# Up projection of a two-layer decoder trunk by seven half products, with the residual parked in DRAM

## The diff under test

Seven half products for 41 of 44 pairs.

The weight pair (two tiles, each split by input channels into halves of 8 chunks) is a 2 x 2 matrix, and so are the rows (halves of channels by alternate quarters of the columns). Seven products of 8 chunks and 2 quarters of 269 columns (261 in layer 1) take the place of eight. VectorE makes four sums of weights of each pair, GpSimd (and once VectorE) the sums of rows once a layer, ScalarE copies product P1 from one pair of banks to another as the start of P2, and takes two snapshots; VectorE adds them to a third pair of banks. The taps then run over the whole row from SBUF, in two halves of 1,072 (1,040) columns. The SBUF for this is that of `h`: before the feed-forward part `h` goes to DRAM, four groups of 8 of w_down are copied to stages by ScalarE and added in DRAM by accumulating DMAs, and before the last group (of 12) `h` is read back. The first three pairs stay as they were, but for two more columns in bands 1 and 2. The core of the diff:

```diff
-FGS = (7, 7, 7, 7, 8, 8)
-FST = (0, 7, 14, 21, 28, 36)
+FGS = (8, 8, 8, 8, 12)
+FST = (0, 8, 16, 24, 32)
+SGS = (8, 8, 8, 8, 8, 4)
+SST = (0, 8, 16, 24, 32, 40)
+PLAIN = 3
...
+        def runs():
+            cut = [FST[q] + 2 for q in range(1, len(FGS))]
+            return [(range(a, z), q) for q, (a, z) in enumerate(zip([PLAIN] + cut, cut + [FC]))]
+        def cycles(js):
+            js = list(js)
+            return list(zip(js + [None], [None] + js, [None, None] + js[:-1]))
...
+            def quarter(l, j, name, out, lhs, rhs, first):
+                for c in range(2):
+                    for k in range(8):
+                        ins = e.matmul(out[:, c, 0:wq(l)], lhsT=lhs[:, 128 * k:128 * k + 128], rhs=rhs(c)[:, k, :], start=first and k == 0, stop=k == 7, skip_group_check=not first)
+                ins.then_inc(*filled.up(l, name, j))
+            def seven(l, js, filler):
+                A, B, E, ws, turn = {}, {}, {}, {}, [0]
+                def next_pair():
+                    turn[0] += 1
+                    return (0, 4, 6)[(turn[0] - 1) % 3]
+                def P1(j):
+                    ws[j] = [next(number) for _ in range(2)]
+                    A[j] = pair_of_banks((l, "A", j), next_pair())
+                    B[j] = pair_of_banks((l, "B", j), 2)
+                    weights(ws[j][0])
+                    w = wb_t[:, ws[j][0] % NWB, 0:1024]
+                    quarter(l, j, "P1", A[j], w, lambda c: x_quad(l, 0, c, 0), True)
+                def P7(j):
+                    E[j] = pair_of_banks((l, "E", j), next_pair())
+                    p.wait_ge(*v_wsum.at(l, j, 3))
+                    p.wait_ge(*v_quad.at(l, "T3"))
+                    p.wait_ge(*g_sum.at(l, "T3"))
+                    quarter(l, j, "P7", E[j], wb_t[:, ws[j][1] % NWB, 0:1024], lambda c: x_quad(l, 0, c, 1), True)
+                def P6(j):
+                    p.wait_ge(*a_quad.at(l, "seed", j))
+                    p.wait_ge(*v_wsum.at(l, j, 2))
+                    p.wait_ge(*g_sum.at(l, "T", 2, 1))
+                    quarter(l, j, "P6", A[j], wsum(j, 1), lambda c: xsum(l, 1, c), False)
+                def P2(j):
+                    p.wait_ge(*v_wsum.at(l, j, 4))
+                    quarter(l, j, "P2", B[j], wb_t[:, ws[j][0] % NWB, 1024:2048], lambda c: x_quad(l, 8, c, 0), False)
+                    filled.note("w", ws[j][0])
+                def P5(j):
+                    p.wait_ge(*a_quad.at(l, "snap2", j))
+                    p.wait_ge(*v_wsum.at(l, j, 1))
+                    quarter(l, j, "P5", A[j], wsum(j, 0), lambda c: xsum(l, 0, c), False)
+                def P3(j):
+                    p.wait_ge(*a_quad.at(l, "snap4", j))
+                    p.wait_ge(*v_wsum.at(l, j, 4))
+                    quarter(l, j, "P3", A[j], wsum(j, 2), lambda c: x_quad(l, 8, c, 1), False)
+                def P4(j):
+                    p.wait_ge(*v_quad.at(l, "C22", j))
+                    p.wait_ge(*g_sum.at(l, "T", 3, 1))
+                    weights(ws[j][1])
+                    quarter(l, j, "P4", E[j], wb_t[:, ws[j][1] % NWB, 1024:2048], lambda c: xsum(l, 2, c), False)
+                    filled.note("w", ws[j][1])
+                for cur, prev, _ in cycles(js):
+                    if cur is not None:
+                        P1(cur)
+                    else:
+                        banks.n = next_pair()
+                        filler()
+                    if prev is not None:
+                        P3(prev)
+                    if cur is not None:
+                        P6(cur)
+                    if prev is not None:
+                        P4(prev)
+                    if cur is not None:
+                        P2(cur)
+                        P5(cur)
+                        P7(cur)
...
+            def down_last(l):
+                q, ws, outs = len(FGS) - 1, {}, {}
+                nk = FGS[q]
+                def part(m, b, ks):
+                    lo, hi = fb(l, b)
+                    key = (l, "down", q, m, b)
+                    if b == 0 and ks[0] == 0:
+                        ws[m] = next(number)
+                    w = weights(ws[m])
+                    if ks[0] == 0:
+                        outs[key] = bank(key)
+                        p.wait_ge(*v_act.at(l, FST[q] + nk - 2))
+                    if ks[-1] == nk - 1:
+                        p.wait_ge(*v_act.at(l, FC - 1))
+                    chain(outs[key][:, 0:hi - lo], ks, lambda k: w[:, 0, k, :], lambda k: CT[l][:, (FST[q] + k) % 16, lo:hi], ks[0] == 0, key if ks[-1] == nk - 1 else None)
+                    if b == 2 and ks[-1] == nk - 1:
+                        filled.note("w", ws[m])
+                for n, (m, b) in enumerate(DOWN_ORDER[0:6]):
+                    part(m, b, range(nk - 1))
+                    if n in (0, 1):
+                        yield
+                for m, b in DOWN_ORDER[0:6]:
+                    part(m, b, range(nk - 1, nk))
+                for m, b in DOWN_ORDER[6:]:
+                    part(m, b, range(nk))
             def ffn(l):
-                for q in range(len(FGS)):
-                    js = list(range(FST[q], FST[q] + FGS[q]))
-                    if q == 0:
-                        up(l, q, js[0:2])
-                        js = js[2:]
-                    for n, j in enumerate(js):
-                        up(l, q, [j])
-                        if 0 < q < len(FGS) - 1 and n == 1:
-                            down(l, q - 1)
-                down(l, len(FGS) - 2)
-                down(l, len(FGS) - 1)
+                up(l, [0, 1])
+                for j in range(2, PLAIN):
+                    up(l, [j])
+                for js, q in runs():
+                    todo = down(l, q) if q < len(FGS) - 1 else down_last(l)
+                    def filler():
+                        next(todo)
+                        next(todo)
+                    seven(l, js, filler)
+                    for _ in todo:
+                        pass
...
+            def copied_quad(l, name, j, out, bank):
+                e.activation(out=out, in_=bank, func=AF.Identity).then_inc(*a_quad.up(l, name, j))
+            def seed(l, j):
+                a.wait_ge(*filled.at(l, "P1", j))
+                copied_quad(l, "seed", j, banks_of(l, "B", j), banks_of(l, "A", j))
+            def snap_2(l, j):
+                a.wait_ge(*filled.at(l, "P6", j))
+                if j - 2 >= PLAIN:
+                    a.wait_ge(*v_quad.at(l, "C21", j - 2))
+                copied_quad(l, "snap2", j, snap2(l, j), banks_of(l, "A", j))
+            def snap_4(l, j):
+                a.wait_ge(*filled.at(l, "P5", j))
+                if j - 1 >= PLAIN:
+                    a.wait_ge(*v_quad.at(l, "C22", j - 1))
+                copied_quad(l, "snap4", j, snap4(l), banks_of(l, "A", j))
+            def upper(l, j, side):
+                a.wait_ge(*filled.at(l, "P3" if side else "P2", j))
+                if j - 2 >= PLAIN:
+                    a.wait_ge(*v_tap.at(l, j - 2, "state"))
+                copied_quad(l, ("C11", "C12")[side], j, quad(l, j, 0, side), banks_of(l, "BA"[side], j))
+                quad_freed(l, "BA"[side], j, a_quad)
+            def tap_row(l, j, i):
+                n = W - fb(l, 0)[0]
+                if i == 0:
+                    a.wait_ge(*a_quad.at(l, "C11", j))
+                    a.wait_ge(*a_quad.at(l, "C12", j))
+                    a.wait_ge(*(v_act.at(l, j - 2) if j - 2 >= PLAIN else v_act.at(l, PLAIN - 1, 2)))
+                else:
+                    a.wait_ge(*v_quad.at(l, "C21", j))
+                    a.wait_ge(*v_quad.at(l, "C22", j))
+                    a.wait_ge(*(v_act.at(l, j - 1) if j - 1 >= PLAIN else v_act.at(l, PLAIN - 1, 2)))
+                e.activation(out=row_acc(j, i)[:, 0:n], in_=up_row(l, j, i)[:, 4:4 + n], func=AF.Identity, scale=cs("ffw", (l * FC + j) * 6 + 3 * i + 2)).then_inc(*a_tap.up(l, j, i))
+            def silu_row(l, j):
+                n = W - fb(l, 0)[0]
+                a.wait_ge(*v_tap.at(l, j, 0, "sample"))
+                e.activation(out=row_acc(j, 0)[:, 0:n], in_=row_acc(j, 0)[:, 0:n], func=AF.Silu).then_inc(*a_gate.up(l, "ffn", j))
+            def staged(l, q, m, b):
+                lo, hi = fb(l, b)
+                key = (l, "down", q, m, b)
+                a.wait_ge(*filled.at(*key))
+                if staged_before[q, m]:
+                    a.wait_ge(*s_acc[slot_of[q, m]].at(l, *staged_before[q, m]))
+                e.activation(out=stg(slot_of[q, m], ROW)[:, lo - fb(l, 0)[0]:hi - fb(l, 0)[0]], in_=bank_of(key)[:, 0:hi - lo], func=AF.Identity).then_inc(*a_down.up(*key))
+                banks.freed(key, a_down)
...
+            def weight_sums(l, j, only=(1, 3, 2, 4)):
+                i0, i1 = (TILE_OF["w_up", l * 2 * FC + a * FC + j] for a in range(2))
+                a11, a12 = wb_t[:, i0 % NWB, 0:1024], wb_t[:, i0 % NWB, 1024:2048]
+                a21, a22 = wb_t[:, i1 % NWB, 0:1024], wb_t[:, i1 % NWB, 1024:2048]
```

(225 more changed lines are left out.)

118 lines of the change are left out of this document (82 added, 36 removed).

## The computation

```python
# two layers; D = 2048, D_FF = 5632, all in (tokens, channels)
h = h + concat([y_pool, y_conformer, y_shortconv]) @ w_out
hn = rmsnorm(h, norm_ffn)
up = hn @ w_up                                   # (tokens, 2*D_FF)
upc, new_ffn = causal_dwconv(st_ffn, up, ffn_conv)   # depthwise, width 3, state kept
h = h + (silu(upc[..., :D_FF]) * upc[..., D_FF:]) @ w_down
gate = sigmoid(rmsnorm(h, norm_ple) @ ple_gate)
h = h + (p_i @ ple_proj) * gate
```

## Where the time went without the edit

| | |
|---|---|
| time of the kernel before, median of 3 | 3056.12 us (3054.34 to 3200.7) |
| span of the profiled execution, slowest of 8 cores | 3053.6 us (cores 3041.0 to 3053.6) |
| TensorE busy | 2992.6 us (98%), 20,747 matmuls |
| VectorE, ScalarE, GpSimd busy | 1766.5 (58%), 863.8 (28%), 529.2 us (17%) |
| chain that ended last: TensorE | 93% (85% of the span in the line of all full products) |
| VectorE on the taps from PSUM | 610.2 us, 1056 instructions |
| VectorE on adding to the residual | 349.7 us, 672 instructions |
| DMA queue of the weights | 213.48 MB, 42% of 16 engines |
| mean granted TensorE clock | 0.995 of full |

### One profiled run, no edit

One profiled execution on the slowest core, in us unless ns is written; L12 is line 12 of the kernel. 1 busy time (PEld: TensorE's weight loads), 2 busy tenths in 40 slices (PEclk: granted clock), 3 DMA queues, 4 the chain that ended last, 5 costly groups with the idle time before them and its releaser, 6 DMA issues.

```text
span 3053.6 us, 57461 instructions; the slowest of 8 cores (3041.0 to 3053.6 us)
## 1 busy us (share of the span) xinstructions
PE 2992.6 (98%) x20747; PEld 1944.0 (64%) x20747; DVE 1766.5 (58%) x3719; ACT 863.8 (28%) x1692; POOL 529.2 (17%) x751
## 2 busy tenths in 40 slices
PE   7899999999999999999999999999999999999997
PEld 4566665666666666666666666666666666666664
DVE  3475437656565656646545753565656565665656
ACT  4132123212121213306541412231212131331465
POOL 0130141100000000006322302301010000001531
PEclk9999999999999999999999999999999999999998
DMA  8644625544444444453356357345444544444443
GB/s 193 141 78 85 107 49 100 97 76 75 76 76 76 76 76 72 73 82 65 62 103 131 61 92 112 66 84 98 74 81 75 83 80 78 70 78 79 70 70 126
DMA packets 122565, 263.19 MB, mean 86 GB/s; under 512 B 36272, under 2 KB 64432, under 8 KB 122288
## 3 DMA queue, kind: packets, MB, share of 16 engines
q0 software_dynamic: 74112, 213.48, 42.0%
q1 hardware_dynamic: 43152, 39.06, 4.8%
q10 hardware_dynamic: 5024, 6.98, 0.9%
HBM read 449.11 MB, written 15.97 MB: 152 GB/s over the span
## 4 chain that ended last, share of the span: by engine, by line
PE 93%; DVE 2%; DMA 2%; ACT 1%; issue 1%; SPq 0%; DVEq 0%; POOL 0%; ACTq 0%; POOLq 0%
PE ps L403 85%; PE ps L598 6%; PE ps L504 2%; DMA wb<-w_up 1%; DMA h<-xT 1%; DVE xa L1135 0%; DVE xb L1135 0%; DMA wb<-w_in 0%; DVE h L1229 0%; SPq L1468 0%; DMA xb<-U 0%; DVE U L1057 0%; ACT L724 0%; ACT U L780 0%; DVE h L1128 0%
## 5 line engine op out<-in xcount | busy, mean ns | idle before, releaser
L403 PE MATMUL ps<-xa,wb 128*128 128x364 bf16 (+6 forms) x8736 | 1336.9, 315 | 25.4 <-DMA wb<-w_in 15.3
L403 PE MATMUL ps<-xb,wb 128*128 128x364 bf16 (+6 forms) x8736 | 1311.0, 312 | 2.1 <-DMA wb<-w_up 1.3
L403 PEld LDWEIGHTS ps<-xa,wb 128*128 128x128 bf16 x8736 | 852.8, 98 | 497.8 <-issue 36.0
L403 PEld LDWEIGHTS ps<-xb,wb 128*128 128x128 bf16 x8736 | 852.5, 98 | 450.0 <-issue 5.6
L1176 DVE SCALAR_TENSOR_TENSOR U<-ps,cstt,U 128x348 f32<-128x348 f32 (+3 forms) x1056 | 610.2, 578 | 227.5 <-ACT U L844 138.8
L844 ACT ACTIVATE U<-ps,cstt 128x364 f32<-128x364 f32 (+2 forms) x528 | 292.4, 554 | 1249.8 <-PE ps L403 1249.8
L1128 DVE TENSOR_TENSOR h<-ps,h 128x364 f32<-128x364 f32 (+4 forms) x672 | 349.7, 523 | 418.7 <-PE ps L403 273.2
L1340 POOL DMA_DIRECT2D wb<-w_up x176 | 93.6, 532 | 1042.7 <-PE ps L403 1042.7
L1409 POOL TENSOR_TENSOR U<-U 128x364 f32<-128x364 f32 (+4 forms) x231 | 198.8, 862 | 272.5 <-ACT U L826 247.9
L826 ACT ACTIVATE U<-h 128x364 bf16<-128x364 f32 (+4 forms) x270 | 133.8, 496 | 264.6 <-DVE h L1128 210.0
L1169 DVE COPY ps<-ps 128x2 f32<-128x2 f32 x296 | 49.9, 169 | 223.7 <-ACT U L844 223.6
(11 more groups left out here) (130 smaller groups left out, 1402.3 us busy)
## 6 DMA issues: line engine op xcount, KB each, us to landing
wb<-w_up POOLq DMA_DIRECT2D x176, 512.0 KB, 5.2
wb<-w_in POOLq DMA_DIRECT2D x68, 512.0 KB, 7.1
wb<-w_down POOLq DMA_DIRECT2D x64, 448.0 KB, 5.3
wb<-w_out POOLq DMA_DIRECT2D x32, 512.0 KB, 5.5
wb<-w_down POOLq DMA_DIRECT2D x32, 512.0 KB, 5.5
wb<-ple_gate POOLq DMA_DIRECT2D x32, 512.0 KB, 5.1
h<-xT SPq DMA_DIRECT2D x8, 728.0 KB, 13.1
yT<-h SPq DMA_DIRECT2D x8, 728.0 KB, 3.3
```

What stands on the lines that cost most here:

```text
L403: ins = e.matmul(out, lhsT=lhs(k), rhs=rhs(k), start=first and k == ks[0], stop=key is not None and k == ks[-1])
```

## Timing with the edit

Slower: a run takes 4.7% more time than it did.

The changed kernel is slower: 3197.8 and 3200.8 us against 3054 us, a ratio of 1.0474 (95% interval 1.0453 to 1.0495), about 145 us more. Executions in which one die or both ran at a lower clock are left out, three here and those of the later runs.

A forecast was written before the change was run, and what follows sets the result against it. TensorE was taken as the bound, by matmul columns. Pair gain of 111 us, less 20 for starts and drains and 12 for row sums, gave about 79 net, DMAs hidden: 2975 us, range 2905 to 3085.

The forecast's parts named there:

- a piece was priced as a plain store: Down groups: accumulating DMAs at the output store's rate, 2.5 us a piece, 40 of about 30 free us, four stages absorbing the rest.
- The rival that it named: Down groups: adding in DRAM costs twice the store, 5 us a piece; 240 us, 3215 in all; slower by over 2%: 0.18.
- the gain of the pairs: Runs of pairs: 13.1 us cycles in layer 0 and 12.75 in layer 1 leave 111 us of gain.
- Slower by over 2%: Whole kernel: the outcome of a time more than 2% above the kernel before, given a chance of 0.18.
- 91 forecast before the row sums: Runs of pairs: 111 us of gain less 20 for pipeline starts and drains, before 12 for GpSimd's sums.
- the row sums: Start of each layer: GpSimd's sums of rows delay the first pairs by some 6 us, 12 in all.
- seven half products take 12.7 and 12.3 us a pair: TensorE, per pair: 112 matmuls at about 113 and 110 ns replace 96 taking 14.5 or 14.1 us.
- 13.1 and 12.75 had been forecast: Steady pairs: cycle in us for layers 0 and 1, with VectorE's work 13.0 at most, 10.6 with faster all-bf16 sums.
- two ScalarE instructions: Between pairs: after VectorE's last step, 1.2 and 0.7 us on ScalarE before the next pair's P1 gets its bank.
- The starts and drains: Ten runs of pairs: each starts and drains its pipeline at about 2 us, 20 in all.
- the row of f32 input that the prediction had as its bound: VectorE, per pair: four weight sums of 1,024 elements at no more than 1.2 us each; all-bf16 might take half.

## Looking back

### Why the prediction was wrong

**The main cause: adding into DRAM by DMA fills the DMA engines.** The changed kernel takes 3199 us against 3054. With the accumulating DMAs cut to 16 columns it took 3072.7 us, and with all their bytes written but not added 3072.6 us: 127 of the 145 us are the adding itself. A piece of some 530 KB brings 3.6 us of work for all 16 DMA engines when it is added and 1.8 us when it is written; 16 pieces and the weight loads, at about 0.47 of the engines over 56 us, need about 84 us in a down group (the part of w_down for 8 pairs) that TensorE could do in 56. The group lasts some 71 us, and the rest of the DMA work goes on beside the next pairs. The DMA share there is 1.02 to 1.05. ScalarE waits 276 us for stages, the four SBUF buffers that hold a piece until its DMA has landed, and TensorE stands 104 us behind it, with stretches at a lower granted clock after the waits (0.65 over the 13 us behind one of them).

**The step that failed: a piece was priced as a plain store.** The prediction took 2.5 us for each piece from the output store (728 KB in 3.3 us) and let four stages hide the rest, so that the DMAs cost nothing. For writing that would have been enough: 1.8 us, and no time lost. The rival that it named, adding at twice a store and 5 us a piece, was right in kind and too high in size, 240 us for 127: the pieces bring 3.6 us. No row of the kernel before could price it, as that kernel has no DMA that adds. That the rival's 3215 us lies near the measured 3199 is luck: its adding was too dear by about as much as the gain of the pairs was too high and the other costs too low. Slower by over 2% had been given 0.18; the time of 3199 us lies far outside 2905 to 3085. The 224 us between 2975 and 3199 are about 127 of adding, 66 of gain that did not come (91 forecast before the row sums, 25 measured), 19 more for the row sums, and 13 of spill and restore.

**The gain of the pairs: right in the matmuls, wrong in the loop.** That seven half products take 12.7 and 12.3 us a pair was nearly so: the step was 115 to 117.5 ns, not 113, and in layer 1 112 to 114, not 110, so 13.0 and 12.6. But a pair took 13.45 and 13.19 us, where 13.1 and 12.75 had been forecast. The prediction saw two ScalarE instructions between VectorE's last step of a pair and the next pair's first product on TensorE. In fact three stand between VectorE's last step and its own next one, a copy out of PSUM that VectorE needs (a snapshot) being the third, so that the loop closes within one pair: 11.0 us of VectorE and 2.46 of ScalarE. With the adding, the residual's traffic and most of the row sums taken out, and matmuls cut to 240 columns (102.8 ns), a steady pair took as long as with 269. TensorE was no longer what set the pair, and the forecast 111 us of gain (its own figures give 113) would have been 80 at best (41 pairs, 14.5 less 13.45 and 14.1 less 13.19), before starts and drains. With no residual traffic and next to no row sums the whole kernel took 3028.7 us: 25 us are what the half products bring when all three other costs are off.

**The row sums: right in place, too small in size.** 12 us had been set down for the delay of the first pairs. With GpSimd's sums of rows cut to an eighth the time fell by 31 us, from the changed kernel and again from the one without the residual's traffic. What was missed is that they hold VectorE: eight of its instructions took 14.0 us beside them and 4.7 without. The Trainium skill, page "SBUF — State Buffer", section "Who interferes with whom", says that a VectorE instruction with two SBUF inputs contends with a GpSimd instruction that reads SBUF; this trace agrees, with 14.0 against 4.7 us.

**Spill and restore were left out of the sum.** Narrowed to 16 columns on top of the narrow adding, the DMAs that park the residual in DRAM and fetch it back gave back 13 us (3072.7 to 3059.7).

**The starts and drains** of the ten runs of pairs were put at 20 us in all. With no residual traffic and next to no row sums, the runs of pairs took 1140 us where 1198 were due at the old pace, 58 us won of the 80 that steady pairs should win, and the down groups between them took 454 where 438 were due. So starts, drains and the waits next to them cost some 38 us, VectorE's work on the sample states in some pairs among them; no run took them apart. The stretch ahead of the pairs still took 109 us where 94 were due, and that is not accounted for one by one either.

### What to carry to other kernels

Before work is moved to a DMA that adds, price one such DMA by itself: here writing the same bytes took half of the engines' work or less. When a change takes time from the bounding engine, walk the loop of the others from their last step back to their own next first step, and see how many pairs it spans: the new limit is the loop's sum, not the busiest engine's. Cutting TensorE's work further in a test kernel and seeing no gain shows at once that it has stopped being the bound.

### What the runs showed of the hardware that was not expected

- The packets of a DMA that adds some 530 KB into DRAM took 3.0 us of the 16 engines (391 ns for one of 4,288 bytes), those of one that writes the same 1.3 us (168 ns). With the weights' own packets, which grew longer beside them, it was 3.6 against 1.8 us; near full DMA share the rates were 157 to 165 GB/s beside 229.
- In a down group TensorE did 14 matmuls in 14 us at a granted clock of 0.59, and went on at a mean of 0.65 in the 13 us behind, part of it at 1.2 GHz: the first 16 matmuls of the run, of 269 columns, took 3.76 us, where 16 take 2.0 at 2.4 GHz.
- A matmul of 240, 261 or 269 columns took 102.8, 112.2 and 115.4 ns from one to the next, over 96 in a row, with a weight load of 97 to 99 ns for each hidden behind it. The Trainium skill, page "TensorE: Matmul & The Clock Gate", section "Back-to-back issue gap", gives columns / 2.4 + 2.5 ns for an isolated matmul at the full clock, by which an estimate is 102.5, 111.3 and 114.6, and says that streams with weight loads depart from it. These streams agree with it within 1 ns, but the products that read the sums of rows took 117.5 with 269 columns.
- VectorE's sums of 1,024 elements with both inputs and the output in bf16 took 0.69 us; the row of f32 input that the prediction had as its bound was 1.22.
